# Hybrid decoder block on eight cores: the output projection, query and key-score work of each block chained behind one another in the expert stage, weights staged in bf16 in memory, and first-key one-hots written by GpSimd

## The diff under test

- The merge weights, the output weights, the query weights and the keys are cast to bf16 in memory by five DMAs that GpSimd starts during attention; the stages load these copies over the SyncE queue.
- During attention 28 casts of the expert tables are started and not 44; the other 16 are started one per head.
- The output projection leaves the merge stage. A head now begins with it: 16 matmuls of a block into P[4] and P[5], the residual addition by VectorE into one of four buffers, its store to memory, then the norm and the rest as before. For this the merged rows lie in `hbuf` and the attention tiles where `mix` was. The score staging `sst` has one buffer and not two.
- The heads of blocks 0 to 3 start every 3 steps from step -142, those of blocks 4 to 15 every 8 steps from step -128, between the steps of the routes. BASE is unchanged.
- The one-hots of the first keys were one VectorE operation for 8 tokens; they are now 8 GpSimd operations, each of which compares the index row with the key in `k1f`, a float32 copy that ScalarE makes.

```diff
+    wga_b = nc.dram_tensor("wga_b", [D, D], BF16, kind="Internal").ap()
+    wat_b = nc.dram_tensor("wat_b", [D, D], BF16, kind="Internal").ap()
+    wo_b = nc.dram_tensor("wo_b", [D, D], BF16, kind="Internal").ap()
+    wq_b = nc.dram_tensor("wq_b", [D, D], BF16, kind="Internal").ap()
+    sk_b = nc.dram_tensor("sk_b", [128, 2048], BF16, kind="Internal").ap()
...
+        mixh = harena(8, 8).bitcast(BF16).rearrange("p (k t) -> p k t", k=8)
...
-                        e.tensor_tensor(out=mix[:, n, c * 512:(c + 1) * 512], in0=P[2 * (i % 2) + 1][:], in1=sig[i % 2][:],
+                        e.tensor_tensor(out=mixh[:, n, c * 512:(c + 1) * 512], in0=P[2 * (i % 2) + 1][:], in1=sig[i % 2][:],
                                         op=ALU.mult).then_inc(glu_out, 1)
...
+            ma = mix[:].rearrange("p k t -> p (k t)")
+            qbd = ma[:, 0:8192].rearrange("p (j b c) -> p j b c", j=2, b=NB)
+            kT_a = ma[:, 8192:10240]
+            v_a = ma[:, 10240:12288].rearrange("p (b n) -> p b n", b=NB)
+            BMa = [ma[:, 12288 + i * 2048:14336 + i * 2048].bitcast(F32) for i in range(2)]
...
-                        for i in range(11):
-                            e.wait_ge(p_done, 16 * a + 1 + i * 16 // 11)
-                            cast_tables(e, 20 + 11 * a + i)
+                        for i in range(7):
+                            e.wait_ge(p_done, 16 * a + 1 + i * 16 // 7)
+                            cast_tables(e, 20 + 7 * a + i)
...
+                        if a == 1:
+                            for o, i in ((wga_b, w_in[:, 3072:4096]), (wat_b, w_attn), (wo_b, w_out), (wq_b, w_pq), (sk_b, skbd)):
+                                e.dma_start(out=o, in_=i).then_inc(wcast, 16)
...
+                    e.wait_ge(wcast, 80)
+                    load_rows(e, w_ga, wga_b.rearrange("(k p) n -> p k n", p=128), 8, wga_in)
+                    load_rows(e, w_at, wat_b.rearrange("(k p) n -> p k n", p=128), 8, wat_in)
+                    e.wait_ge(mg_add, 32)
...
-                    load_rows(e, w_ga, w_in_v[:, :, 3072:4096], 8, wga_in)
-                    load_rows(e, w_at, w_attn.rearrange("(k p) n -> p k n", p=128), 8, wat_in)
-                    load_rows(e, w_o, w_out.rearrange("(k p) n -> p k n", p=128), 8, wo_in)
...
-                    e.wait_ge(wo_in, 128)
-                    e.wait_ge(mg_add, 32)
-                    for i in range(2 * NB):
-                        b, half = i // 2, i % 2
-                        if i >= 4:
-                            e.wait_ge(h_out, i - 3)
-                        for k in range(8):
-                            ins = e.matmul(P[i % 4][:], lhsT=mix[:, k, b * 128:(b + 1) * 128], rhs=w_o[:, k, half * 512:(half + 1) * 512],
-                                           start=k == 0, stop=k == 7)
-                        ins.then_inc(o_mm, 1)
...
-                    for i in range(2 * NB):
-                        b, hc = i // 2, slice((i % 2) * 512, (i % 2 + 1) * 512)
-                        e.wait_ge(o_mm, i + 1)
-                        e.wait_ge(xe_in[b % 2], 16 * (b // 2 + 1))
-                        e.tensor_tensor(out=hbuf[:, b, hc], in0=P[i % 4][:], in1=xe[b % 2][:, hc], op=ALU.add).then_inc(h_out, 1)
...
-HEAD0, HEADGAP = -152, 3
-FIRST = -152
+
+HEAD = tuple(-142 + 3 * b for b in range(4)) + tuple(-128 + 8 * b for b in range(12))
+FIRST = -142
...
+        Uall = sbuf(s2, "Uall", [128, NU * 1024], BF16)
+        Ub = [Uall[:, i * 1024:(i + 1) * 1024] for i in range(NU)]
+        sst = Uall[:].bitcast(F32)
+        xgo = sbuf(s2, "xgo", [128, 8192], BF16)
+        xg = [xgo[:, i * 4096:(i + 1) * 4096].rearrange("p (j k n) -> p j k n", j=4, k=8) for i in range(2)]
+        w_o = xgo[:].rearrange("p (k n) -> p k n", k=8)
+        xe = [hbuf[:, 4 + i, :] for i in range(4)]
+        late = sbuf(s2, "late", [128, 4608], BF16)
+        Ab = [late[:, i * 512:(i + 1) * 512] for i in range(3)]
         two = sbuf(s2, "two", [128, 8192], BF16)
-        xn2b = [two[:, i * 1024:(i + 1) * 1024] for i in range(2)]
-        xT = [two[:, 2048 + i * 1024:3072 + i * 1024] for i in range(2)]
+        xn2b = [late[:, i * 1024:(i + 1) * 1024] for i in range(2)]
+        xT = [late[:, 2048 + i * 1024:3072 + i * 1024] for i in range(2)]
         qpT = two[:, 4096:5120].rearrange("p (h t) -> p h t", h=8)
         sk = two[:, 5120:7168].rearrange("p (h n) -> p h n", h=8)
         sqj = two[:, 7168:8192]
         osb = [two[:, 4096 + i * 1024:5120 + i * 1024].bitcast(F32) for i in range(NHS)]
-        hsb = [sbuf(s2, "hsb%d" % i, [128, 512]) for i in range(NHS)]
+        hsb = [late[:, 1536 + i * 1024:2560 + i * 1024].bitcast(F32) for i in range(NHS)]
...
+        k1f = sbuf(s2, "k1f", [128, 128])
+        e1_ok, k1_ok = sem("first_key_onehots_ready"), sem("first_keys_copied")
...
+                load_rows(e, w_o, wo_b.rearrange("(k p) n -> p k n", p=128), 8, wo_in)
+                for b in range(4):
+                    e.dma_start(out=xe[b], in_=x[b * 128:(b + 1) * 128, :]).then_inc(xe_in[b], 16)
+                load_rows(e, wq, wq_b.rearrange("(k p) n -> p k n", p=128), 8, wq_in)
+                e.dma_start(out=two[:, 5120:7168], in_=sk_b).then_inc(sk_in, 16)
+
                 def head(b):
+                    yield from pad(2)
+                    e.wait_ge(h_out, 2 * (b + 1))
+                    e.dma_start(out=hd[b], in_=hbuf[:, b % 4, :]).then_inc(hd_in[b % 4], 16)
+                    if b + 4 < NB:
+                        e.dma_start(out=xe[b % 4], in_=x[(b + 4) * 128:(b + 5) * 128, :]).then_inc(xe_in[b % 4], 16)
                     yield from pad(4)
                     e.wait_ge(xT_done, b + 1)
                     e.dma_start(out=xd[b], in_=xT[b % 2]).then_inc(xd_in[b % 2], 16)
-                    e.dma_start(out=hd[b], in_=hbuf[:, b, :]).then_inc(hd_in, 16)
                     yield from pad(4)
                     e.wait_ge(s_out, 4 * (b + 1))
-                    e.dma_start(out=sd[b], in_=sst[b % 2]).then_inc(sd_in[b % 2], 16)
+                    e.dma_start(out=sd[b], in_=sst).then_inc(sd_in, 16)
                     yield
 
                 def route(b):
                     if b:
                         e.wait_ge(s_free, b)
-                    e.wait_ge(sd_in[b % 2], 16 * (b // 2 + 1))
+                    e.wait_ge(sd_in, 16 * (b + 1))
...
-                load_rows(e, wq, w_pq.rearrange("(k p) n -> p k n", p=128), 8, wq_in)
-                e.dma_start(out=two[:, 5120:7168], in_=skbd).then_inc(sk_in, 16)
 
                 def head(b):
+                    cast_tables(e, 48 + b)
+                    yield from pad(2)
...
-                    yield from pad(MAP_AT + MM_LAG - 29)
-                    for t in range(MAP_STEPS + 1):
+                    yield from pad(MAP_AT - 29)
+                    e.wait_ge(k1_ok, b + 1)
+                    for t in range(MAP_STEPS + 1 + MM_LAG):
+                        for q in BATCHES[t] if t < MAP_STEPS else ():
+                            n = 16 * b + q
+                            if n >= NE:
+                                e.wait_ge(m_mm, 2 * (n - NE + 1))
+                            for j in range(8):
+                                ins = e.tensor_scalar(out=E[n % NE][:, 0, j, :], in0=iota_b[:], scalar1=k1f[:, 8 * q + j:8 * q + j + 1],
+                                                      scalar2=None, op0=ALU.is_equal)
+                            ins.then_inc(e1_ok, 1)
                         for c in range(4):
-                            if STEP_OF[4 * c + 3] + 1 == t:
+                            if STEP_OF[4 * c + 3] + 1 + MM_LAG == t:
                                 m = 4 * b + c
                                 e.wait_ge(m_out, 8 * (m + 1))
                                 e.dma_start(out=mapd[m], in_=stg[m % 2][:]).then_inc(st_in[m % 2], 16)
...
+                seen = {"maps": 0, "heads": 0}
+
                 def head(b):
-                    yield from pad(2)
+                    if b == 0:
+                        e.wait_ge(wo_in, 128)
+                    else:
+                        e.wait_ge(h_out, 2 * b)
+                    if seen["maps"]:
+                        e.wait_ge(m_out, seen["maps"])
+                    for half in range(2):
+                        for k in range(8):
+                            ins = e.matmul(P[4 + half][:], lhsT=mixh[:, k, b * 128:(b + 1) * 128], rhs=w_o[:, k, half * 512:(half + 1) * 512],
+                                           start=k == 0, stop=k == 7)
+                        ins.then_inc(o_mm, 1)
+                    seen["heads"] = b + 1
+                    yield from pad(4)
                     e.wait_ge(xn2_done, b + 1)
...
-                            e.wait_ge(e_ok, 3 * (n + 1))
+                            e.wait_ge(e_ok, 2 * (n + 1))
+                            e.wait_ge(e1_ok, n + 1)
+                            if n < 64:
+                                e.wait_ge(h_out, 2 * seen["heads"])
```

(93 more changed lines are left out.)

14 lines of the change are left out of this document (3 added, 11 removed).

## The program it belongs to

```python
def block(x):                      # one of 8 sequences, x: (2048, 1024), one sequence per core
    xn = rms_norm(x, ln1_g)
    u_s5, q, k, v, gate_logits = split(xn @ w_in)      # widths 512, 1024, 256, 256, 2048
    g_s5, g_attn = split(sigmoid(gate_logits + b_gate))
    y_s5 = s5_mixer(u_s5, ...) @ w_s5_branch           # state-space scan, gelu, glu
    y_attn = sliding_window_attention(q, k, v, ...) @ w_attn_branch   # window of 128
    h = x + (g_s5 * y_s5 + g_attn * y_attn) @ w_out
    xn2 = rms_norm(h, ln2_g)
    return h + peer_mixer(xn2, w_query, sub_keys, u_tab, v_tab)

def peer_mixer(xt, w_query, sub_keys, u_tab, v_tab):
    q = (xt @ w_query).reshape(t, 8, 2, 64)
    s = einsum('thkd,hknd->thkn', q, sub_keys)         # 16 lists of 128 key scores per token
    vals, idx = top_k(s, 16)
    cand = (vals[:, :, 0, :, None] + vals[:, :, 1, None, :]).reshape(t, 8, 256)
    best, pos = top_k(cand, 16)
    i1 = take_along_axis(idx[:, :, 0], pos // 16)      # first key
    i2 = take_along_axis(idx[:, :, 1], pos % 16)       # second key
    expert = i1 * 128 + i2                             # 128 slots per token, 16384 experts
    gate = softmax(best)
    a = einsum('cd,ced->ce', xt, u_tab[expert])
    return einsum('ce,ced->cd', gate * gelu(a), v_tab[expert])
```

## The kernel as it stood

| what | value |
|---|---|
| time, three executions | 4064.88, 4068.07 and 3763.48 us |
| time of the profiled execution | 3758.09 us, slowest core's span 3756.4 us, cores 3737.1 to 3756.4 us, clocks 0.855 to 0.864 |
| busy share of the span | TensorE 74%, VectorE 65%, ScalarE 31%, GpSimd 13% |
| residual additions of the output projection (L1039) | 32 of 692 ns, from 1187.2 to 1241.2 us |
| query matmuls of the heads (L1315) | from 1262.4 to 1417.4 us, one head every 10.15 us |
| product with the norm's gain (L1468) | 128x1024, 1.27 us in the trace at 1393.79 us |
| memory traffic | 561.41 MB read, 176.16 MB written |

### One profiled run, no edit

How to read it: one execution, slowest core, us unless ns; L and a number is a source line. 1 busy time by engine, 2 the same in 40 slices (tenths; PEclk the granted TensorE clock), 3 DMA queues, 4 the chain that set the end, 5 groups by cost and what they waited for, 6 DMA issues and landing times.

```text
span 3756.4 us, 51654 instructions; the slowest of 8 cores (3737.1 to 3756.4 us)
## 1 busy us (share of the span) xinstructions
PE 2765.4 (74%) x14992; PEld 1364.6 (36%) x14992; DVE 2440.1 (65%) x6029; ACT 1149.2 (31%) x1792; POOL 493.3 (13%) x474
## 2 busy tenths in 40 slices
PE   2424855455369662116888899999989999999999
PEld 1311322222124461113433444444444444444444
DVE  6665234544412159997999989999889889533333
ACT  4511244344311352223233332333323333311111
POOL 3321111100032112211111101110111101000000
PEclk8757976688579885557999999999999999999999
DMA  4148758876941551116555677676667666776664
GB/s 108 59 94 124 113 56 107 101 90 79 118 79 51 155 202 71 77 59 208 180 180 176 193 239 245 213 219 208 209 218 246 199 212 202 226 228 197 186 189 150
DMA packets 356078, 588.33 MB, mean 157 GB/s; under 512 B 42848, under 2 KB 187488, under 8 KB 341472
## 3 DMA queue, kind: packets, MB, share of 16 engines
q1 hardware_dynamic: 309104, 415.61, 35.7%
q0 software_dynamic: 46704, 169.43, 23.9%
HBM read 561.41 MB, written 176.16 MB: 196 GB/s over the span
## 4 chain that ended last, share of the span: by engine, by line
PE 41%; DVE 15%; issue 5%; DMA 2%; ACT 2%; POOL 1%; SPq 1%; DVEq 0%; ACTq 0%; POOLq 0%
PE P L1371 18%; PE P L1361 18%; PE P L1345 2%; PE P L1315 2%; DVE hbuf L1568 1%; DVE oh L1501 1%; DVE two L1532 1%; DVE trin L1515 1%; DVE E L1532 1%; DVE hbuf L1550 1%; DVE E L1535 1%; DMA s_sb<-sd 1%; DVE two L1535 1%; DVE cand L1450 1%; ACT stg L1398 1%
## 5 line engine op out<-in xcount | busy, mean ns | idle before, releaser
L1371 PE MATMUL P<-hbuf 128*128 128x512 bf16 x4096 | 986.5, 384 | 94.7 <-DVE hbuf L1568 82.8
L1361 PE MATMUL P<-xg,Ub 128*128 128x512 bf16 x4096 | 980.8, 383 | 16.0 <-DMA Ub<-ub 16.0
L1433 ACT ACTIVATE Ab<-P 128x512 bf16<-128x512 f32 x512 | 305.9, 597 | 1111.2 <-PE P L1361 1095.1
L1371 PEld LDWEIGHTS P<-hbuf 128*128 128x128 bf16 x4096 | 399.2, 99 | 604.6 <-issue 146.0
L1361 PEld LDWEIGHTS P<-xg,Ub 128*128 128x128 bf16 x4096 | 395.3, 99 | 462.6 <-issue 36.5
L1550 DVE TENSOR_TENSOR hbuf<-Ab,wq 128x512 bf16<-128x512 bf16 x512 | 241.2, 471 | 292.7 <-ACT Ab L1433 284.3
L1424 ACT CAST stg<-P 128x512 bf16<-128x512 f32 x512 | 275.1, 590 | 508.4 <-PE P L1345 508.4
L1568 DVE TENSOR_TENSOR hbuf<-P,hbuf 128x512 f32<-128x512 f32 x476 | 326.8, 687 | 113.0 <-PE P L1371 112.6
L1272 POOL TENSOR_TENSOR oh<-oh,idxf 128x2048 bf16<-128x2048 bf16 x32 | 132.4, 4137 | 367.2 <-DVE oh L1498 325.3
L859 PE MATMUL P<-PTs,ones_bf 128*128 128x512 bf16 x124 | 56.6, 551 | 161.5 <-ACT PTs L892 161.5
L1345 PE MATMUL P<-E 128*128 128x128 bf16 x1024 | 92.6, 243 | 105.1 <-DVE E L1535 100.4
(11 more groups left out here) (230 smaller groups left out, 3755.1 us busy)
## 6 DMA issues: line engine op xcount, KB each, us to landing
Ub<-ub SPq DMA_DIRECT2D x512, 256.0 KB, 3.5
hbuf<-vb SPq DMA_DIRECT2D x512, 256.0 KB, 4.3
mapd<-stg POOLq DMA_DIRECT2D x64, 1024.0 KB, 5.5
wq<-mapd SPq DMA_DIRECT2D x64, 1024.0 KB, 7.0
ub<-peer_u POOLq DMA_DIRECT2D x32, 1024.0 KB, 24.7
vb<-peer_v POOLq DMA_DIRECT2D x32, 1024.0 KB, 25.1
sd<-stg SPq DMA_DIRECT2D x16, 1024.0 KB, 5.0
s_sb<-sd SPq DMA_DIRECT2D x16, 1024.0 KB, 7.4
```

The costliest lines, as they stand in the source:

```text
L1361: ins = e.matmul(P[S % 2][:], lhsT=Ub[S % NU][:, k * 128:(k + 1) * 128], rhs=xg[g % 2][:, :, k, :], start=k == 0, stop=k == 7)
L1371: ins = e.matmul(P[2 + p.n % 2][:], lhsT=Wb[:, t % 16, (p.o // 2) * 128:(p.o // 2 + 1) * 128], rhs=Vb[:, t % 16, (p.o % 2) * 512:(p.o % 2 ...
L1433: e.activation(out=Ab[S % 3][:], in_=P[S % 2][:], func=AF.Gelu).then_inc(gel, 1)
```

## Timing with the edit

New time over old: 1.0185, so slower.

| | kernel before | changed kernel |
|---|---|---|
| median of four runs, us | 3915.37 | 3994.65 |
| undisturbed runs, us | 3763.48, 3765.86 | 3830.92, 3834.97, 3837.22 |
| span of the profiled execution, us | 3756.4 | 3829.4 |
| ratio, changed to before | | 1.0185, 95% interval 1.0156 to 1.0215 |

The medians also hold slower runs, which in the changed kernel show a lower granted clock on cores 4 to 7 (down to 0.756); the ratios, the profiles and the times given for the experiments are of the undisturbed runs. The change made the kernel 1.9% slower, about 3835 us; the forecast was 3625 us.

What follows compares the result with a forecast made beforehand. The prediction took VectorE to set the stretch ahead of the expert loop and TensorE to bound the loop. 3758 less 110 less 25 is about 3623 us; it predicted 3625 us, range 3545 to 3715.

Steps and rivals of the forecast that it cites:

- The earlier start of the first route: Between the merge's end and the first score load: routing starts some 110 us earlier than 1321, weights included.
- two terms that were off in opposite directions: Merge's weight wait of 60.2 us falls to 25 to 30, gaining about 30; four heads before routing take about 55 us.
- The work of the heads between the routes: Ahead of the expert loop, VectorE takes on twelve heads: two additions and one product each, about 32 us.
- new waits: Ahead of the expert loop, VectorE waits for GpSimd and TensorE: perhaps 20 us, nearly cancelling its relief of about 50.
- the price of a short GpSimd operation: First-key one-hots on GpSimd: 0.35 to 0.45 us each with a fixed part, 3 to 3.6 us per batch of eight.
- the budget it was held against: GpSimd's eight short operations must fit a batch about every 5 us; claimed to fit, without much room.
- The gain in the loop: Expert loop, bound by TensorE: VectorE loses 157 us, gives back part of some 100 us of idle; 25 us taken.
- The way to the other side: Short GpSimd operations take 0.8 us or more; expert loop stretches over 200 us, to about 3850 us; slower given 0.08.

## Review

### Why the prediction was wrong

The main cause of the slowdown is the move of the first-key one-hots to GpSimd. With that part alone undone, the changed kernel took 3693.5 us, 0.983 of the kernel before; with that part alone added to the kernel before, it took 3902 us against 3760. Everything else in the change is worth about 65 us (spans 3756.4 to 3691.0), and GpSimd's one-hots cost about 138 us (3691.0 to 3829.4). By stretches, the prediction had the first route start 110 us earlier, the way from there to the expert loop unchanged and the loop 25 us shorter; measured were 100 us earlier, 135 us longer and 38 us longer.

**The earlier start of the first route came, out of two terms that were off in opposite directions.** The prediction said that routing starts 110 us earlier. It started 99.9 us earlier (1321.3 to 1221.4). The merge's first matmul came 46 us earlier (30 forecast), its wait for weights down from 60.2 to 20.6 us. The way from the merge's last matmul to the first load of scores took 86 us, where 55 was forecast and 141 was the value before: the last load of weights and keys for the heads landed only at 1188.4, 53 us after that matmul. That the sum is within 10 us of the forecast is in part luck.

**The work of the heads between the routes was priced rightly.** The prediction put twelve heads at 32 us and new waits at 20. With VectorE writing all one-hots the stretch from the first load of scores to the expert loop was 449.3 us against 421.0 before: 28 us, about the heads' own work. The 20 us for new waits is the term of this sum that failed: in the changed kernel, where GpSimd's one-hots are waited for, the stretch took 556.1 us, 107 more.

**The step that failed first is the price of a short GpSimd operation.** The prediction took a quarter of a 128x512 operation (1.15 us) and a small fixed part, 0.35 to 0.45 us each and 3 to 3.6 us for eight. The shortest 128x128 comparison took 0.590 us, the mean was 0.69, and eight without a gap took 5.16 us. Scaling down from one long operation hides the fixed part: one 128x1024 comparison measured 2.84 us, so, on a straight line between the two sizes, there are 0.27 us per instruction and 2.5 ns per element. Eight short ones pay the fixed part eight times, and the element is dearer as well than the 2.25 ns that the 128x512 operation gives even with its fixed part left in.

**The second failed step is the budget it was held against.** "A batch about every 5 us" was VectorE's pace with 0.82 us for these one-hots in it. GpSimd needs at least 16 x 5.16 = 83 us per block, and its sum for the router (3.7 us) and its two products (8.1 us), which the prediction did not add, bring that to 94, where the blocks of the kernel before came every 86 to 89 us. Measured in one block of the changed kernel, it was busy 107.9 of 113.5 us: 90.1 us of comparisons (0.70 us each beside VectorE's work), the 11.8 us for the router, and 6 us of DMA starts and small operations of the heads. The row of that stretch (its length, GpSimd's busy time and instructions, clock, DMA share, GB/s):

```profile
1449.90:1563.40 113.50, 107.91 (x144) 0.67 0.45 128
```

ScalarE's copy of the first keys, one per block, shows the new pace. In the changed kernel:

```profile
1336.28 0.30 ACT L1459 CAST k1f<-P 128x128 f32<-128x128 bf16 x1
...
1449.91 0.32 ACT L1459 CAST k1f<-P 128x128 f32<-128x128 bf16 x1
...
1563.40 0.32 ACT L1459 CAST k1f<-P 128x128 f32<-128x128 bf16 x1
...
1674.38 0.32 ACT L1459 CAST k1f<-P 128x128 f32<-128x128 bf16 x1
```

With the one-hots back on VectorE and nothing else changed:

```profile
1337.62 0.30 ACT L1451 CAST k1f<-P 128x128 f32<-128x128 bf16 x1
...
1437.08 0.32 ACT L1451 CAST k1f<-P 128x128 f32<-128x128 bf16 x1
...
1535.84 0.32 ACT L1451 CAST k1f<-P 128x128 f32<-128x128 bf16 x1
...
1628.45 0.32 ACT L1451 CAST k1f<-P 128x128 f32<-128x128 bf16 x1
```

A block takes 111 to 114 us where VectorE needs 93 to 99, which is 47 us over three blocks. Then comes the last of the four, which has no other route beside it: from its copy to the first matmul of the loop it took 1777.5 - 1674.4 = 103 us against 46, another 57 us. That tail of 16 batches runs at GpSimd's pace while the others are mostly idle (from 1700 to 1750 us GpSimd is busy 49.9 us, VectorE 18, ScalarE 10 and TensorE 9), and it is the part that an argument from busy shares cannot show. Together they are 104 of the 107 us that the stretch lost to GpSimd (556.1 against 449.3).

**The gain in the loop did not exist.** The prediction gave the loop 25 us back, because VectorE would be relieved of 157 us there. VectorE's busy time in the loop fell by only 78 us (1530.1 with its own one-hots, 1452.4 in the changed kernel), and the loop did not get shorter. The loop took 2014.1 us before, 2016.1 with the one-hots on VectorE and 2051.9 with them on GpSimd. With VectorE writing them ahead of the loop and GpSimd inside it, the loop was 37 us longer than with VectorE everywhere, while TensorE waited 28.0 us there for one-hots of GpSimd and VectorE 58.1 us for GpSimd's router sum `cand`, which now stands behind one-hots in GpSimd's order. With VectorE writing all one-hots neither wait appears. How the 37 us divide between the two waits is not isolated by a run. In the changed kernel TensorE's wait in the loop (us, times) is the same, by the view of the comparisons' source line:

```profile
who waited for it (us, times):
  PE P L1390: 28.0, 23
```

Even with one wide comparison in place of eight short ones, at which GpSimd has room and TensorE does not wait for it, the loop was 14 us longer and not shorter: VectorE had 256 operations less and almost the same busy time over the kernel (2425.6 against 2430.6 us), as its own operations got longer.

**The way to the other side was named, at too high a threshold.** The prediction's own rival was a slow short GpSimd operation, but it asked for 0.8 us each and put the loss, over 200 us, into the loop. At 0.69 us the kernel was already slower, and most of the loss, 107 of 138 us, came ahead of the loop, where the rival did not look.

The rival reason is that the heads between the routes make engines with a fixed order wait for one another. It is ruled out by the two runs that part the changes: the stretch ahead of the loop grew by 28 us with the heads and without GpSimd's one-hots, and by 110 us with the one-hots and without the heads.

### What to carry to other kernels

Before work moves to an idle engine, price its smallest instruction from a row of that size, or from two sizes on that engine, and not from a fraction of a long one; then add up that engine's work per period of the stage and compare it with the period, the work it already has included. Look also at the end of the stage, where the last batches run with nothing beside them: there an engine that is slower per batch is exposed in full. And an engine whose relief is to bring time must be the one that the stage waits for: VectorE 84% in place of 93% busy bought nothing in a loop paced by TensorE.

### What the runs showed of the hardware

- GpSimd's `tensor_scalar` comparison with bf16 in and out: 0.590 us for 128x128 and 2.83 us for 128x1024 at best, so about 0.27 us fixed and 2.5 ns per element, if the time is a straight line between the two. The Trainium skill says in "GPSIMD Engine Reference", section "4.1 Engine selection", that one-input operations there run roughly at line rate. Here it was 2.5 ns per element against 0.67 ns in VectorE's 128x1024 two-input comparison (684 ns, its fixed part included), so the measurement decides against using that rule for this operation.
- GpSimd at work makes some of VectorE's bf16 operations with two inputs longer. Between 2200 and 2900 us the product 128x512 took 431 ns in the mean with GpSimd mostly idle and 527 in the run with wide comparisons, the 128x1024 product 684 and 1006 ns, while `TENSOR_REDUCE`, with one input, stayed at 2271 ns and the 128x512 addition with one input in PSUM at 684 and 683 ns. The Trainium skill says in "GPSIMD Engine Reference", section "1. Specifications", that both engines share SBUF interfaces, with contention for VectorE instructions in a two-port mode or with two SBUF inputs. The trace agrees as far as these operations go.
- The other way round, comparisons are longer beside VectorE's bf16 operations. In the changed kernel the 255 that ran beside no operation of VectorE took 594 ns in the mean, and all 2048 took 689. Of the 13 that took over 2 us, 11 lie beside VectorE's 128x2048 one-hots and two beside its product with the norm's gain. The longest, 4.82 us, spans two of the former. The traces show these side by side; no run parts them.

```profile
1638.90 2.28 DVE L1559 TENSOR_TENSOR oh<-iota_b,rf 128x2048 bf16<-128x2048 bf16 x1
1638.94 4.82 POOL L1294 TENSOR_SCALAR E<-iota_b,k1f 128x128 bf16<-128x128 bf16 x1
...
1641.10 2.28 DVE L1562 TENSOR_TENSOR oh<-iota_b,cf 128x2048 bf16<-128x2048 bf16 x1
```
